# Recurrent output projection: waits bank by bank at its start, and the order of VectorE's work around its first half

### Which function is being tuned?

```python
D_MODEL = 1024; D_RNN = 3 * D_MODEL // 2        # 1536 = 12 tiles of 128 rows

def rg_lru(x, w_r, b_r, w_i, b_i, lam):
    r = jax.nn.sigmoid(jnp.einsum('blnc,ncd->blnd', xb, w_r).reshape(...) + b_r)
    i = jax.nn.sigmoid(jnp.einsum('blnc,ncd->blnd', xb, w_i).reshape(...) + b_i)
    log_a = -LRU_C * r * jax.nn.softplus(-lam)
    a = jnp.exp(log_a)
    u = jnp.sqrt(-jnp.expm1(2.0 * log_a)) * (i * x)
    ...                                          # h[t] = a[t] * h[t-1] + u[t]
    return h

def recurrent_mixer(x, w_in, conv_w, conv_b, w_r, b_r, w_i, b_i, lam, w_out):
    gr = x @ w_in
    gate, rec = gr[..., :D_RNN], gr[..., D_RNN:]
    rec = causal_dwconv(rec, conv_w, conv_b)
    h = rg_lru(rec, w_r, b_r, w_i, b_i, lam)
    return (jax.nn.gelu(gate) * h) @ w_out       # the recurrent output projection

h = layer_norm(DN_ALPHA * h + mix, ln1_g[layer], ln1_b[layer])
```

### What was edited?

On TensorE the wait for all the sigmoids ahead of the projection is dropped. The products of the first body wait instead for the first sigmoid of the last set ahead of product 1 of q = 0, and for the second ahead of the rest; the loop over the two bodies of the first part is written out. On VectorE the last gating and the four combinations for the second part stood ahead of all sums of the projection; now the sums of the first body come first, then the last gating, then the sums of the second body, then the wait for the gated tiles and the four combinations of the second part. Nothing is computed that was not computed before.

```diff
--- before.py
+++ after.py
@@ -2299,6 +2299,14 @@
                     if name == "lru_out" and c == 1:
                         pe.wait_ge(S("lru_act"), 12 + 1)
                     moving = lambda k, t, e, c=c: A[:, KD * c + k, t:e]
+                    if name == "lru_out" and c == 0:
+                        first_free = BUFS + 6 * GROUPS - 2
+                        pe.wait_ge(tile_free, first_free)
+                        quads(0, b, u0, count // 2, T, chunk, moving, products=PRODUCTS[:1])
+                        pe.wait_ge(tile_free, first_free + 1)
+                        quads(0, b, u0, count // 2, T, chunk, moving, products=PRODUCTS[1:])
+                        quads(1, b, u0, count // 2, T, chunk, moving)
+                        continue
                     if name == "mix_out" and c == 0:
                         quads(0, b, u0, count // 2, T, chunk, moving)
                         mlstm_turn(pe, 8)
@@ -2320,7 +2328,8 @@
                         quads(i, b + 2 * c, u0 + KD * c, count // 2, T, chunk + c, moving)
 
             def projection(name, T):
-                pe.wait_ge(tile_free, BUFS + TILES[name])
+                if name != "lru_out":
+                    pe.wait_ge(tile_free, BUFS + TILES[name])
                 down(name, UNITS[name], BODIES[name], CHUNKS[name], T)
 
             def norm(name, T, centred, summed=False):
@@ -2803,6 +2812,14 @@
                                     c(v.scalar_tensor_tensor(out=z, in0=x, scalar=ALPHA, in1=psum, op0=ALU.mult, op1=ALU.add))
                                 v.tensor_tensor(z, add, z if chained else psum, ALU.add).then_inc(q_added, 1)
 
+                    if name == "lru_out" and part == 0:
+                        body(0)
+                        lru_gated(GROUPS - 1)
+                        body(1)
+                        dve.wait_ge(S("lru_act"), 12 + 1)
+                        for n in range(1, 5):
+                            moving(chunk + 1, n, KS[name][1] // 2, acts_of(1), H, T)
+                        continue
                     if name == "mix_out" and part == 0:
                         body(0)
                         dve.wait_ge(S("ml_out"), 8 + 1)
@@ -2998,10 +3015,6 @@
                 lru_squares(i)
                 lru_sum(i, 2, "12")
                 lru_scan(i)
-            lru_gated(GROUPS - 1)
-            dve.wait_ge(S("lru_act"), 12 + 1)
-            for n in range(1, 5):
-                moving(CHUNKS["lru_out"] + 1, n, 2, acts_of(1), T1 // 2, T1)
             down("lru_out", T1)
             ln("lru", "ln1_g", 0)
             ffn(0, T1, "lru")
```

### What did one profiled run look like?

One profiled execution on the slowest core, in us unless ns is written; L12 is line 12 of the kernel. 1 busy time (PEld: TensorE's weight loads), 2 busy tenths in 40 slices (PEclk: granted clock), 3 DMA queues, 4 the chain that ended last, 5 costly groups with the idle time before them and its releaser, 6 DMA issues.

```text
span 3351.4 us, 51210 instructions
## 1 busy us (share of the span) xinstructions
PE 3223.4 (96%) x16826; PEld 2607.4 (78%) x16826; DVE 1738.3 (52%) x2869; ACT 1032.5 (31%) x2112; POOL 1215.6 (36%) x968
## 2 busy tenths in 40 slices
PE   8999999999999999998999999989999899899997
PEld 7777888867777788885546888878888588688886
DVE  6674545555555545644546555355453534454544
ACT  3433223123332323213317343133221334223311
POOL 4333445323221345441001444444444231444443
PEclk9999999999999999998999999989999899899999
DMA  3222222221111122221210211222222112122222
GB/s 135 76 82 95 81 94 75 82 81 59 57 52 51 62 94 76 81 94 63 65 55 20 70 56 57 82 69 81 94 82 94 60 61 64 51 82 94 81 94 75
DMA packets 68680, 249.49 MB, mean 74 GB/s; under 512 B 7568, under 2 KB 7568, under 8 KB 68544
## 3 DMA queue, kind: packets, MB, share of 16 engines
q1 hardware_dynamic: 68544, 247.72, 22.6%
HBM read 245.59 MB, written 2.10 MB: 74 GB/s over the span
## 4 chain that ended last, share of the span: by engine, by line
PE 90%; DVE 5%; ACT 2%; issue 2%; DMA 0%; DVEq 0%; SPq 0%; ACTq 0%
PE psum L2293 55%; PE psum L504 6%; PE psum L2228 5%; PE psum L2429 4%; PE psum L1847 3%; PE psum L1407 2%; PE psum L1434 2%; PE psum L1872 1%; PE psum L536 1%; PE psum L2441 1%; PE psum L1461 1%; PE psum L574 1%; PE psum L558 1%; PE psum L1453 1%; DVE stream L2804 1%
## 5 line engine op out<-in xcount | busy, mean ns | idle before, releaser
L2293 PE MATMUL psum<-scratch 128*128 128x256 f32 (+1 forms) x3600 | 814.1, 382 | 0.1
L2293 PEld LDWEIGHTS psum<-scratch 128*128 128x128 f32 x3600 | 683.8, 190 | 105.0 <-issue 0.5
L3073 POOL TENSOR_TENSOR scratch<-w_ring 128x512 f32<-128x512 f32 (+2 forms) x160 | 202.3, 1264 | 1129.9 <-DMA w_ring<-units 794.2
L2517 ACT ACTIVATE scratch<-psum 128x264 f32<-128x264 f32 (+1 forms) x480 | 185.1, 387 | 876.2 <-PE psum L2293 853.5
L2890 DVE TENSOR_TENSOR scratch<-scratch,psum 128x264 f32<-128x264 f32 (+1 forms) x264 | 108.3, 424 | 494.6 <-PE psum L2293 467.2
L2293 PE MATMUL psum<-scratch,w_ring 128*128 128x256 f32 (+1 forms) x1200 | 275.6, 382 | 0.0
L2293 PEld LDWEIGHTS psum<-scratch,w_ring 128*128 128x128 f32 x1200 | 227.9, 190 | 34.9
L2293 PE MATMUL psum<-acts,w_ring 128*128 128x264 f32 (+1 forms) x1088 | 246.5, 384 | 3.3 <-ACT scratch L2648 1.2
L2293 PEld LDWEIGHTS psum<-acts,w_ring 128*128 128x128 f32 x1088 | 206.5, 190 | 36.7 <-issue 2.5
L2590 ACT ACTIVATE scratch<-scratch,params 128x528 f32<-128x528 f32 (+1 forms) x176 | 144.4, 821 | 274.0 <-DVE scratch L2890 274.0
L3080 POOL TENSOR_TENSOR scratch<-w_ring 128x512 f32<-128x512 f32 (+2 forms) x160 | 227.2, 1421 | 0.0
(11 more groups left out here) (477 smaller groups left out, 4923.4 us busy)
## 6 DMA issues: line engine op xcount, KB each, us to landing
w_ring<-units SPq DMA_DIRECT2D x463, 512.0 KB, 3.7
residual<-x_t SPq DMA_DIRECT2D x4, 528.0 KB, 6.2
out_t<-residual SPq DMA_DIRECT2D x4, 512.0 KB, 2.8
params<-cols SPq DMA_DIRECT2D x1, 568.5 KB, 10.4
gate_w_sb<-gate_w SPq DMA_DIRECT2D x1, 96.0 KB, 9.9
```

What stands on the lines that cost most here:

```text
L2293: mm = nc.tensor.matmul(out, weights(k), moving(k), start=(p in (1, 2, 5) and k == 0), stop=(k == h - 1), skip_group_check=(p != 2))
L2517: nc.scalar.activation(kept(q, n, H), quad_bank(q, p, H, b), ACT.Copy).then_inc(q_copied, 1)
L3073: g.tensor_tensor(s(1), row(1, 0), row(1, 1), ALU.add).then_inc(q_weight, 1)
```

### How long did it take before?

| what | value |
|---|---|
| median of three runs | 3355.65 us (3354.38 to 3356.65) |
| the profiled execution, its own time | 3353.14 us |
| its span in the trace | 3351.4 us |
| TensorE matmul (PE) busy | 3223.4 us, 96% |
| VectorE (DVE) busy | 1738.3 us, 52% |
| GpSimd (POOL) busy | 1215.6 us, 36% |
| ScalarE (ACT) busy | 1032.5 us, 31% |
| share of the chain that ended last: PE, DVE, ACT, issue | 90%, 5%, 2%, 2% |
| mean granted TensorE clock | 0.978 |

### What happened to the run time?

The edit hardly moved the run time (-0.22%).

| | before | after |
|---|---|---|
| median, twenty runs each | 3354.51 us (3346.56 to 3357.97) | 3345.71 us (3343.36 to 3351.12) |
| the profiled execution, own time | 3353.14 us | 3346.10 us |
| its span | 3351.4 us | 3344.3 us |
| PE / DVE / POOL / ACT busy | 3223.4 / 1738.3 / 1215.6 / 1032.5 us | 3220.0 / 1743.0 / 1213.1 / 1032.5 us |
| mean granted TensorE clock | 0.978 | 0.978 |

The ratio of the times is 0.9978, with a 95% interval of 0.9972 to 0.9985: 0.22% faster, 7.4 us, by the interval 5.0 to 9.4; the two medians lie 8.8 us apart. Of the 3.4 us that TensorE is less busy, 1.5 are matmuls that had run at a lower clock.

A forecast was written before the change was run, and what follows sets the result against it. TensorE was taken to set the time around the change. Its terms, 1.2 + 2.95 + 1.5 - 0.3 = 5.4 us off that chain, gave 3350.3 us, 0.16% less, with a range of 3347.9 to 3353.0 us.

The forecast's parts named there:

- loads are released by its products and shift along: Weight loads follow TensorE's products, so they move with its earlier work; no term for them in the sum.
- the low clock: Sixteen matmuls of product 3 behind the second stop take 5.24 us instead of 3.72; 1.5 us to be saved.
- The start, 1.2 us for one wait per bank: Start of the recurrent projection: TensorE idles 1.23 us for three sigmoids; with a wait per bank 1.2 us go.
- the second stop: TensorE's 2.95 us ahead of product 3, waiting for sum "22" behind VectorE's gating and combinations; 0.3 us left.
- covered, barely: Four combinations behind the second body's sums, some 3 us, fit within 3.6 us of products needing none.
- the late combinations and a slipped transfer: Strongest slower way: GpSimd-slowed combinations hold second-part product 6, clock falls, next-stage transfer slips; near 3363 us.

### Why the kernel became faster, and where the prediction was wrong

The kernel took 0.9978 of its former time (0.9972 to 0.9985), a median of 3345.71 us where 3350.3 was forecast, below the range that began at 3347.9. The forecast had the direction and the main mechanism. The steps that failed are two terms of its sum: the weight loads, put at nothing because "loads are released by its products and shift along", gave 1.2 us, and the low clock, put at 1.5 us, was worth 2.4 us on average. Together that is 2.1 us more than the forecast had, and the gain measured by the ratio, 7.4 us, is 2.0 more than its 5.4. The base added to the miss, as told below.

**The main cause** is the new order on VectorE. Product 3 of the projection's first body needs the sums "22", and those stood in VectorE's queue behind the last gating and four combinations that nobody needed yet. TensorE stood still for 2.95 us and then worked at a lower clock. With the new order and the loops written out, and TensorE still waiting for all sigmoids, the kernel took 0.9979 of the time (0.9970 to 0.9989), nearly all of the gain. The stretch around the projection, from the start of the recurrent mixer's last matmuls to the mean behind the projection, took 79.49 us where the same waits and written-out loops with the old order took 85.75: 6.3 us. The written-out loops without the new order shortened nothing overall (85.75 us against 85.34 and 86.97 in two traces of the kernel before), as what they saved in other places went into a longer stop and slow matmuls behind it.

**Step by step.**

- *The start, 1.2 us for one wait per bank: the size was near, the reason incomplete.* The time from product 3 of the recurrent mixer's last group (the last matmuls ahead of the projection) to the projection's first matmul fell from 3.28 to 1.88 us, so 1.40. Of this 0.38 came from the loop being written out: with the loop alone written out and every wait kept, the start took 2.89 us. The bank waits themselves gave 1.0 us once the order was new (stretches of 78.36 and 78.48 us against 79.49). With the bank waits, the written-out loops and the old order, the second stop was 4.18 us in place of 2.95; with the loops alone it was 3.81. Counted from that same product 3, VectorE's last scan ended at 17.2 us in all kernels with the old order, however early the projection began, and the second stop ended at 27.6 to 28.3 us. The 0.7 us between these ends went with where GpSimd's combinations, which came 20.0 to 20.1 us behind the projection's first matmul, fell among VectorE's sums. The forecast took the two stops as independent. In its sum this did no harm, because the order removed the second one.
- *The second stop, 2.95 us less 0.3 that the sum "22" would still cost: right.* Products 5 and 3 ran in one row of 7.62 us in place of 7.28, so 0.34 us stayed.
- *The clock, 1.5 us: mis-sized.* The figure was read from one execution, in which sixteen matmuls took 5.24 us instead of 3.72. In a second trace of the same kernel, after the same stop of 2.94 us, they took 6.84 us with the granted clock at 0.50, the lower of its two levels (1.2 GHz of 2.4), for over 6 us. Five traces with a stop there gave 5.24, 5.40, 6.40, 6.71 and 6.84 us, on average 6.1: a loss of 2.4 us. That is 0.9 us more than the forecast had. With the new order the clock stayed at 1.00 there. The Trainium skill, "TensorE: Matmul & The Clock Gate", section "What's actually happening", has the array throttled by default and released by activity, with two states; the traces agree, 0.50 in whole stretches behind each stop and 1.00 later. The same section says that the point of change varies with when the work happens to fall; the two executions of this kernel differ by 1.6 us behind the same stop, and no run here shows the reason.
- *The four combinations that now come late, "covered, barely": wrong by 0.3 us.* In the second part product 6 became due at 260.15 us and its combination was ready at 260.14; the part up to product 4 took 7.44 us in place of 7.12. The four were counted as 3 us from the rows where VectorE had worked alone; beside GpSimd the first two took 1.23 and 1.12 us instead of 0.71 each.
- *"Loads are released by its products and shift along": the missed term, 1.2 us.* In the last body of the projection the kernel before waited 0.81 us for a weight load and took 14.19 us; afterwards it took 13.03. Neither the waits nor the order did that, but TensorE's loop over two bodies, which the change happens to write out: with only this loop written out the body took 13.15 us and no load was late. In both traces of the kernel before, a 16 KB instruction packet ran within about half a microsecond of the first of these issues, one issue took 0.92 to 1.05 us instead of 0.38, and the median landing time was 6.4 us instead of 4.2 to 4.5; in none of six traces without the loop. That the packet delays the load is an inference from this coincidence; it was not moved by itself. The wait was to be seen in the trace of before, and the forecast did not ask whether it would stay.
- *The base.* The forecast took off from 3355.65 us, the median of three runs that lay within 2.3 us; twenty runs gave 3354.51, spread over 11 us. That is 1.1 us of the 4.6 us between forecast and median; with the right base the range would have begun at 3346.8, still above 3345.71. As a ratio the forecast was 0.9984, within the measured interval, so the times alone do not refute the gain of 5.4 us; the traces do, by the two terms above.

With the measured sizes the sum comes to 1.4 + 2.6 + 2.4 + 1.2 = 7.6 us, and the late combinations' 0.3 off makes 7.3. A wait of 0.36 us for a sum in the second part, which the forecast did not have either, went with VectorE's loop (with TensorE's loop alone written out it stayed): 7.7 us in all, against 7.4 by the ratio (5.0 to 9.4). The two pairs of traces gave 7.0 and 8.5 us, and the 1.5 between them is the clock.

The forecast named the late combinations and a slipped transfer as the way to a slower kernel: the first cost 0.3 us and kept the clock at full, the second did not occur.

### What carries over to other kernels?

Do not add two stops of one engine before asking what sets the end of the later one. Here VectorE's queue set it, and with that queue unchanged starts of TensorE up to 1.4 us apart moved the end of the later stop by 0.7 us at most, not always to the better; so look for the queue whose order holds back the later stop and begin there. A stop of TensorE has to be priced with the slow matmuls behind it, and that price taken from several executions, since it varied from 1.5 to 3.1 us for the same place. Where a change also writes out a loop, count what happens near its former branch: entry into the loop and a late load together were worth 1.5 us of 7 here.

### What did the runs show of the hardware that was not expected?

- After a stop of 2.9 us the granted clock was at 0.50 for about 3 us in one execution and for over 6 us in another of the same kernel; after 4.18 us the matmuls took 6.40 us, no longer than after 2.94. In these traces the length of the stop did not set the length of the slow time.
- The gating of three tiles took 1.95 us with GpSimd idle and 5.16 us beside GpSimd's combinations, and single ones up to 1.78 us instead of 0.70. The Trainium skill, "SBUF — State Buffer", section "SBUF: two separate sides", describes an exclusive lock between VectorE instructions with two SBUF inputs and GpSimd instructions that read SBUF, as these do; the trace agrees as far as it goes: GpSimd was busy for 3.86 of the 4 us from 232 to 236.
- A stop of TensorE that VectorE sets can change with TensorE's own start, through GpSimd: its combinations came 20.0 to 20.1 us behind the projection's first matmul, and a sum of VectorE that they met took 1.34 us in place of 0.43.
- With the same waits, TensorE's first matmul behind the wait came 0.38 us earlier once the loop that it opened was written out.
